# Two ring places reloaded by halves in the expert stage, with attention and key-scaling work moved between engines

### What does this kernel compute?

```python
# D=1024, T=512 tokens, one layer, float32
h = rmsnorm(x) * (1 + sc1) + sh1
q, k, v, feat, gl = split(h @ w_in)
p = exp(s - m); p = p / (sum(p) + exp(sink - m)); att = p @ v     # 8 heads, 128-token blocks, band of 3 blocks
rw = rwkv7_bidir(feat, ...)                                       # chunked scan, needs a triangular inverse
x = x + gt1 * ((sigmoid(gl_a) * (att @ w_a) + sigmoid(gl_r) * (rw @ w_r)) @ w_out)
# expert choice: 16 experts, 64 tokens each, w_gate and w_up (1024 x 2048), w_down (2048 x 1024)
xe = h2[idx]
x = x + scatter(gt2 * gate * ((silu(xe @ w_gate) * (xe @ w_up)) @ w_down))
out = rmsnorm(x)
```

### What does the change do?

Four edits. In the expert stage the first reload of ring places 0 and 1 is split in two halves of 1 MB, each asked for when the first gate products are through that half, and three groups are gathered ahead of these products in place of four. In attention DVE divides the probabilities by their sum ahead of the turning, ACT copies the turned probabilities out of PSUM, and the product with v is made with v as weights, two heads into the two partition halves of a bank, already turned. The copies into `Pc` go from DVE to ACT. The products for `A_` and `LW` are taken direction by direction, with four `shift`s between them.

```diff
+            for r in range(2):
+                for e in range(2):
+                    sp.wait_ge(sem("ring_half" if r == 0 else "ring_used"), e + 1)
+                    src = exp_w_up[0, e, 0:2 * P, :].rearrange("(p r) n -> p r n", p=P)
+                    load(by(ring[e], 2)[:, r, :], src[:, r, :], f"w{2 + e}_in" if r == 0 else f"ring{e}_in")
+            for j in range(RING + 2, PER_PAIR + RING):
+                sp.wait_ge(sem("ring_used"), j - RING + 1)
+                expert_chunk(j // PER_PAIR, j % PER_PAIR)
...
-            gather(0, 4, 0, 4, 2)
-            first_gate(0)
-            gather(0, 4, 4, KC, 2)
+            gather(0, 4, 0, 3, 2)
+            first_gate(0, True)
+            gather(0, 4, 3, KC, 2)
...
-                pe.wait_ge(sem("o_ready"), q + 1)
...
-                    ins = nc.tensor.transpose(bank(7)[:, m * P:(m + 1) * P], o_nat[:, m * P:(m + 1) * P], ident)
...
-                    pe.wait_ge(sem("probs_ready"), n + 1)
+                    pe.wait_ge(sem("probs_scaled"), n + 1)
...
-                        ins = mm(bank(6)[:, h * HD:(h + 1) * HD], pT[n % 2][:, j * P:(j + 1) * P],
-                                 by(v_nat_att, TT)[:, lo + j, (h // 4) * HD:(h // 4 + 1) * HD],
-                                 start=(j == 0), stop=(j == hi - lo - 1))
+                        for h in range(2):
+                            ins = mm(bank(6 + q % 2)[head(h), k * P:(k + 1) * P],
+                                     by(v_nat_att, TT)[:, lo + j, (k // 2) * HD:(k // 2 + 1) * HD],
+                                     pT[(n + h) % 4][:, j * P:(j + 1) * P], start=(j == 0), stop=(j == hi - lo - 1))
...
+                for h in range(4):
+                    prob_exp(h)
+                if q < 3:
+                    gate_out(3 * q + 2)
+                for h in range(HEADS):
+                    if h < 4:
+                        prob_exp(h + 4)
+                    pT_copy(h)
...
-            s(v.tensor_copy(pcv[:, 0], e5[:, 0, :, :, CHUNK - 1]))
-            for st in range(STEPS):
-                s(v.tensor_copy(pcv[:, 1, :, st], e5[:, 1, :, STEPS - 1 - st, 0]))
...
+            shifted_next = EARLY
             for d in range(DIRS):
                 h = slice(d * 2048, (d + 1) * 2048)
+                s(v.tensor_tensor(A_[:, h], A_[:, h], LC[:, h], ALU.mult))
                 s(v.tensor_tensor(A_[:, h], A_[:, h], KKt, ALU.mult))
...
+                shift(shifted_next)
                 s(v.scalar_tensor_tensor(LW[:, h], LW[:, h], -1.0, KKt, ALU.mult, ALU.mult))
+                shift(shifted_next + 1)
+                shifted_next += 2
...
-                    v.tensor_copy(pT[n % 2][:, 0:w], bank(4 + n % 2)[:, 0:w]).then_inc(sem("pT_ready"), 1)
+                for h in range(0, HEADS, 2):
...
+                    s(v.tensor_tensor(ast[:, 5, h:h + 2], ast[:, 4, h:h + 2], ast[:, 3, h:h + 2], ALU.add))
+                    s(v.reciprocal(ast[:, 5, h:h + 2], ast[:, 5, h:h + 2]))
+                    for n in (h, h + 1):
+                        v.tensor_scalar(pv[:, n, 0:w], pv[:, n, 0:w], ast[:, 5, n:n + 1], None, ALU.mult) \
+                            .then_inc(sem("probs_scaled"), 1)
```

More of the change, by code:

```diff
@@ L148, in hybrid_layer @@
         v_nat = at(176, 8 * KB)
-        p_all, pT = at(48, HEADS * 3 * P), [at(60, 3 * P), at(61.5, 3 * P)]
+        p_all, pT = at(48, HEADS * 3 * P), [at(60, 3 * P), at(61.5, 3 * P), at(174, 3 * P), scan_keep[:, 0:3 * P]]
         gate_stage = [at(168 + 2 * n, T) for n in range(3)]
-        o_nat = at(174, T)
         A_low = [at(104, 8 * KB), at(144, 8 * KB)]
@@ L436, in _ @@
             load(gt2_keep, row(3), "late_rows_in")
-            with sp.Fori(0, EPAIRS - 1) as i:
+            for r in range(2):
[6 more added lines that the diff above has]
+                expert_chunk(j // PER_PAIR, j % PER_PAIR)
+            with sp.Fori(1, EPAIRS - 1) as i:
                 for j in range(RING, PER_PAIR + RING):
@@ L710, in _ @@
             pe.wait_ge(sem("A_made"), 8)
-            def heads_turned(q):
-                pe.wait_ge(sem("o_ready"), q + 1)
-                if q:
-                    pe.wait_ge(sem("attT_ready"), q)
-                for m in range(4):
-                    ins = nc.tensor.transpose(bank(7)[:, m * P:(m + 1) * P], o_nat[:, m * P:(m + 1) * P], ident)
-                ins.then_inc(sem("attT_mm"), 1)
             for q in range(TT):
@@ L730, in _ @@
                     gate_products(g0 + 2 * j, g0 + 2 * j + 2)
-                    if q and j == 1:
-                        heads_turned(q - 1)
                 gate_products(g0 + 8, g0 + 8 + ahead)
@@ L744, in transpose_probs @@
                     ins.then_inc(sem("pT_mm"), 1)
[L746 to L751, removed]
+                if q > 1:
+                    pe.wait_ge(sem("attT_ready"), q - 1)
+                for h in range(2):
+                    transpose_probs(h)
+                for k in range(HEADS // 2):
+                    more = (3 if k < doubled else 2)
                     gate_products(g0, g0 + more)
                     g0 += more
-                    if h == 0 and q:
-                        pe.wait_ge(sem("o_ready"), q)
-                    pe.wait_ge(sem("pT_ready"), n + 1)
-                    for j in range(hi - lo):
-                        ins = mm(bank(6)[:, h * HD:(h + 1) * HD], pT[n % 2][:, j * P:(j + 1) * P],
-                                 by(v_nat_att, TT)[:, lo + j, (h // 4) * HD:(h // 4 + 1) * HD],
-                                 start=(j == 0), stop=(j == hi - lo - 1))
-                    ins.then_inc(sem("pv_mm"), 1)
+                    if k < HEADS // 2 - 1:
+                        for h in range(2 * k + 2, 2 * k + 4):
+                            transpose_probs(h)
+                    n = q * HEADS + 2 * k
+                    pe.wait_ge(sem("pT_ready"), n + 2)
+                    for j in range(hi - lo):
+                        for h in range(2):
+                            ins = mm(bank(6 + q % 2)[head(h), k * P:(k + 1) * P],
+                                     by(v_nat_att, TT)[:, lo + j, (k // 2) * HD:(k // 2 + 1) * HD],
+                                     pT[(n + h) % 4][:, j * P:(j + 1) * P], start=(j == 0), stop=(j == hi - lo - 1))
+                            if j == hi - lo - 1:
+                                ins.then_inc(sem("pv_mm"), 1)
             gate_products(100, 104)
-            heads_turned(TT - 1)
             Tv = Tt.rearrange("p (d x t) -> p d x t", d=DIRS, x=32)
@@ L1148, in couple, with widen @@
                     pe.wait_ge(sem(f"ring{(j + e) % RING}_in"), 48 * i + 16 * ((j + e) // RING + 1))
-            def widen(i, kind, kk):
+            def widen(i, kind, kk, first=False):
                 j = 8 * kind + 2 * kk
                 couple(i, j)
+                if j == RING:
+                    for e in range(2):
+                        pe.wait_ge(sem(f"w{2 + e}_in"), 32)
                 for r in range(2):
@@ L1163, in widen @@
                                 ins.then_inc(sem("ring_used"), 1)
+                            elif first and n == 3:
+                                ins.then_inc(sem("ring_half"), 1)
             def narrow(i, kk):
@@ L1187, in half_narrow @@
                     else:
-                        pe.wait_ge(sem(f"w{2 + e}_in"), 32)
+                        pe.wait_ge(sem(f"w{2 + e}_in"), 48)
                 pe.wait_ge(sem("hidT_ready"), 4 * i + kk + 1)
@@ L1203, in x2_placed, with first_gate @@
                     mm(bank(LAST_BANK[t] + n), ident, by(x2, TT)[:, t, n * 512:(n + 1) * 512], start=True, stop=False)
-            def first_gate(i):
+            def first_gate(i, first=False):
                 pe.wait_ge(sem("xe_ready"), 4 * i + 1)
-                widen(i, 0, 0)
+                widen(i, 0, 0, first)
             def pair(i, last):
@@ L1333, in _ @@
                 att_out(n)
+            pcv = Pc.rearrange("p (s d m) -> p d m s", s=STEPS, d=DIRS)
+            e5 = E_.rearrange("p (d m s t) -> p d m s t", d=DIRS, m=PAIRS, s=STEPS)
+            fn(pcv[:, 0], e5[:, 0, :, :, CHUNK - 1], ACT.Copy)
+            for st in range(STEPS):
+                ins = fn(pcv[:, 1, :, st], e5[:, 1, :, STEPS - 1 - st, 0], ACT.Copy)
+                if st == STEPS - 1:
+                    ins.then_inc(sem("Pc_ready"), 1)
             act.wait_ge(sem("v_T"), 1)
@@ L1356, in _, with prob_exp, pT_copy @@
                 fn(ast[:, 3, :], ast[:, 2, :], ACT.Exp).then_inc(sem("sink_exp"), 1)
-                for h in range(HEADS):
+                def prob_exp(h):
                     fn(pv[:, h, 0:nk * P], pv[:, h, 0:nk * P], ACT.Exp, bias=ast[:, 1, h:h + 1],
                        accum_out=ast[:, 4, h:h + 1]).then_inc(sem("probs_ready"), 1)
-                    if h == 2 and q < 3:
-                        gate_out(3 * q + 2)
+                def pT_copy(h):
+                    n = q * HEADS + h
+                    act.wait_ge(sem("pT_mm"), n + 1)
+                    if n >= 4:
```

(38 more changed lines are left out.)

### What does the profiler show before the change?

How to read it: one execution, slowest core, us unless ns; L and a number is a source line. 1 busy time by engine, 2 the same in 40 slices (tenths; PEclk the granted TensorE clock), 3 DMA queues, 4 the chain that set the end, 5 groups by cost and what they waited for, 6 DMA issues and landing times.

```text
span 1559.5 us, 21760 instructions
## 1 busy us (share of the span) xinstructions
PE 1399.8 (90%) x9331; PEld 670.4 (43%) x9331; DVE 465.1 (30%) x801; ACT 206.0 (13%) x403; POOL 39.0 (3%) x45
## 2 busy tenths in 40 slices
PE   5999899999798995999889889889889889889888
PEld 2444445555676644453243343343343343343232
DVE  3799745851235425101201100201200201200102
ACT  2034002211331111110010010010010010010002
POOL 2003030000000000000000000000000000000000
PEclk9999999999899996999999999999999999999999
DMA  9952142262303456799999999999999999999996
GB/s 349 394 171 85 55 109 81 82 171 60 138 4 133 155 216 276 299 428 428 428 429 428 427 430 428 428 429 429 429 427 429 429 429 427 428 429 429 427 425 256
DMA packets 91556, 485.54 MB, mean 311 GB/s; under 512 B 36107, under 2 KB 53597, under 8 KB 62437
## 3 DMA queue, kind: packets, MB, share of 16 engines
q1 hardware_dynamic: 91437, 484.59, 76.4%
q10 hardware_dynamic: 56, 0.01, 0.0%
HBM read 470.93 MB, written 10.50 MB: 309 GB/s over the span
## 4 chain that ended last, share of the span: by engine, by line
PE 57%; DMA 29%; DVE 9%; issue 2%; ACT 1%; SPq 1%; DVEq 0%; PEldq 0%; ACTq 0%
PE psum L1158 14%; DMA arena<-in_exp_w_up_dram 14%; DMA arena<-in_exp_w_gate_dram 13%; PE psum L1173 9%; PE psum L673 6%; PE psum L1139 4%; PE psum L1071 4%; PE psum L585 3%; DMA arena<-in_ada_w_dram 3%; PE psum L994 2%; PE psum L1262 1%; DVE arena L1553 1%; PE psum L758 1%; PE psum L1193 1%; PE psum L804 1%
## 5 line engine op out<-in xcount | busy, mean ns | idle before, releaser
L1158 PE MATMUL psum<-arena 128*64 128x512 f32 x2048 | 471.1, 617 | 82.7 <-DMA arena<-in_exp_w_up_dram 62.3
L1158 PEld LDWEIGHTS psum<-arena 128*64 128x64 f32 x2048 | 164.8, 142 | 382.1 <-issue 381.8
L1173 PE MATMUL psum<-arena 128*64 128x512 f32 x960 | 209.2, 593 | 7.9 <-issue 6.1
L585 PE MATMUL psum<-arena 128*128 128x512 f32 x336 | 147.7, 600 | 8.9 <-DVE arena L1589 7.5
L1173 PEld LDWEIGHTS psum<-arena 128*64 128x64 f32 x960 | 80.7, 137 | 130.7 <-issue 130.5
L673 PE MATMUL psum<-arena 128*128 128x512 f32 x256 | 123.9, 606 | 0.0
L585 PEld LDWEIGHTS psum<-arena 128*128 128x128 f32 x336 | 63.9, 192 | 90.6 <-issue 87.9
L1969 DVE TENSOR_TENSOR arena<-arena,psum 128x512 f32<-128x512 f32 x32 | 19.8, 682 | 266.9 <-PE psum L1158 266.9
L1983 DVE TENSOR_TENSOR arena<-psum,arena 128x1024 f32<-128x1024 f32 x7 | 8.6, 1225 | 252.9 <-PE psum L1173 252.9
L1961 DVE TENSOR_TENSOR arena<-arena,psum 128x512 f32<-128x512 f32 x32 | 19.8, 682 | 167.6 <-ACT arena L1490 167.6
L1481 ACT ACTIVATE arena<-psum,arena 128x128 f32<-128x128 f32 x64 | 24.3, 457 | 325.5 <-PE psum L1139 325.5
(11 more groups left out here) (281 smaller groups left out, 1128.0 us busy)
## 6 DMA issues: line engine op xcount, KB each, us to landing
arena<-in_exp_w_gate_dram SPq DMA_DIRECT2D x64, 2048.0 KB, 25.0
arena<-in_exp_w_up_dram SPq DMA_DIRECT2D x64, 2048.0 KB, 26.8
arena<-in_exp_w_down_dram SPq DMA_DIRECT2D x60, 2048.0 KB, 26.9
arena<-in_ada_w_dram SPq DMA_DIRECT2D x24, 1024.0 KB, 9.5
arena<-in_w_in_dram SPq DMA_DIRECT2D x16, 1024.0 KB, 5.7
arena<-in_exp_w_down_dram SPq DMA_DIRECT2D x8, 1024.0 KB, 27.0
arena<-in_x_dram SPq DMA_DIRECT2D x2, 2048.0 KB, 8.3
gate_pre<-arena SPq DMA_DIRECT2D x16, 256.0 KB, 6.0
```

The costliest lines, as they stand in the source:

```text
L585: ins = mm(bank(b % 4), by(w_ring[g % 2], KC)[:, k, j * P:(j + 1) * P], by(hT, KC)[:, k, :], start=(k == 0), stop=(k == KC - 1))
L1158: ins = mm(bank(4 * kind + n)[e * 64:(e + 1) * 64, :], by(xeT, KC)[:, k, e * 64:(e + 1) * 64], by(ring[(j + e) % RING], 2)[:, r, n * 512:( ...
L1173: ins = mm(bank(4 + n)[e * 64:(e + 1) * 64, :], by(hidT, FBLK)[:, 4 * kk + b, e * 64:(e + 1) * 64], by(ring[(j + e) % RING], 4)[:, b, n * ...
```

### How fast was the old version?

| what | value |
|---|---|
| time, median of 3 runs | 1563.49 us (1562.85 to 1565.43) |
| profiled execution: time, span | 1561.25 us, 1559.5 us |
| PE busy | 1399.8 us (90%) |
| DVE busy | 465.1 us (30%) |
| ACT busy | 206.0 us (13%) |
| POOL busy | 39.0 us (3%) |
| DMA moved in the slices of the expert stage | 427 to 430 GB/s |
| chain of waits: PE, DMA, DVE | 57%, 29%, 9% |

### What was expected?

It took one chain, nearly always on PE, ahead of the experts, then a DMA stream at 428 GB/s. Gains of 9 + 1 + 0 = 10 us gave 1553.5 us; it predicted 1554 us, range 1547 to 1560.

### What happened to the run time?

Change in run time: -0.25%.

| | before | after |
|---|---|---|
| median | 1562.96 us (8 runs, 1560.78 to 1565.43) | 1559.20 us (8 runs, 1558.53 to 1559.80) |
| ratio, 95% interval | | 0.9975 [0.9965, 0.9984] |
| profiled execution: time, span | 1561.25, 1559.5 us | 1559.51, 1557.8 us |
| PE, DVE, ACT busy | 1399.8, 465.1, 206.0 us | 1395.8, 458.3, 218.5 us |
| chain of waits: PE, DMA, DVE | 57%, 29%, 9% | 56%, 30%, 9% |

The kernel is faster by 3.8 us. The two traces are compared by landmarks on PE: the block of the projection that begins, the first 64x64 product for the inverse, the first 32x32 product of the inverse stage, the first gather of the experts, and the end of the second step of gate products. Starts are from the chain of waits or the timeline.

A forecast was written before the change was run, and what follows sets the result against it.

The forecast's parts named there:

- Moving the Pc copies off DVE: Projection stage: 7.5 + 2.0 = 9.5 us gained, all on the chain, less about 0.5 for what DVE may still make late.
- DVE came late because the Pc copies held it: Projection stage: the copies into Pc were said to hold DVE from 142.90 to 157.74 us, 14.8 us.
- a slow block behind PE's wait of 7.54 us: Projection stage: PE's next block took 8.89 us against 6.93 us for each of the four before; 2.0 us counted as gain.
- then falls well ahead of the block that needs it: Projection stage: with the copies costing nothing on ACT, the first shift was to come well before PE's block needing it.
- Attention: Attention stage: savings on products with v and turning by head, against new waits of PE; net 1 us gained.
- The waits: Attention: PE waits for softmax steps before each query block's first turn, and ACT's copies queue; 2 to 3 us per block, 8 in all.
- the products with v: Attention: two heads side by side take about 0.7 instead of 1.2 us per pair; 6 to 8 us over 16 pairs.
- the turning by head: Attention: the turning done head by head goes away, saving some 2 us.
- Reload by halves: Expert stage: reload starts about 4.5 us sooner, but the next chunk still waits for PE's second step; worth 0 to 0.5 us.
- The sum: Whole kernel: projection 9, attention 1 and reload 0 make 10 us gained, ending at 1553.5 us.

### Why was the prediction right in direction and more than twice too large?

The forecast was 10 us and the kernel gained 3.8 us (ratio 0.9975 [0.9965, 0.9984]). The main cause of what was measured is in the projection stage: there the change recovers 5.4 us, and not the 9 us forecast, because DVE's products with both operands in SBUF stood behind POOL, as the copies had done before them. Another 1.9 us is given back in the attention stretch.

**Moving the Pc copies off DVE, 9 us forecast, 5.4 measured.** The step that failed reads "DVE came late because the Pc copies held it". The copies did fill DVE's rows for 14.8 us, but as waits. POOL ran two operations from 142.88 to 156.30 us; the first copy ended with POOL's first operation, and the eight others ended 1.4 us after its second. With POOL held back until DVE was through, and the copies left on DVE, the nine took 1.8 us and the kernel 1553.8 us, 9.2 us less than before. The edit took away the instructions that waited, not what they waited for: the next DVE products inherited the wait (4.07 and 10.80 us against 2.29 alone), the shifts came late, PE stood 2.6 us ahead of the turning of v, and that turning took 5.50 us and not 3.95, as the granted clock was down to 0.50 (1.2 GHz) in it. With POOL held back in the changed kernel too, the two products took 2.29 us each, PE didn't wait there, the clock stayed at 1.00 and the stretch shrank by another 4.2 us. The forecast also counted 2.0 us for a slow block behind PE's wait of 7.54 us, without a cause. That was the clock too: the granted clock was 0.50 from 174 to 180 us there, and wait and slow block are both gone after the change. The Trainium skill states the rule on the page SBUF — State Buffer, section Who interferes with whom: VectorE (DVE) and GpSimd (POOL) share one pair of SBUF ports, whoever issues first holds it for the whole instruction, operations with two SBUF inputs need it beside a GpSimd instruction that reads SBUF, copies can need it, and an operation with at most one SBUF input outside the two-port modes does not. The traces agree, as the durations above show for copies and products, and on the last point too: four DVE products with one operand in PSUM took 2.48 us beside POOL, as without it. The forecast also said that the first shift "then falls well ahead of the block that needs it". That held, since five blocks ran in 34.60 us with no wait; the fourth shift, which the turning of v needs, did not.

**Attention, 1 us gain forecast, 1.9 us loss measured.** Two terms were summed. The waits were sized at 8 us, and PE waited 7.5 us ahead of turnings, against 1.8 us before in the whole stretch, so 5.7 us more. The saving was sized at 6 to 8 us for the products with v and 2 us for the turning by head. The second held: the four turnings by head had taken 0.44 us each, 1.8 us in all. The first is the term that failed. The two partition halves do run together, and a pair of heads holds PE 0.80 us and not 1.22 in the two query blocks that see three key blocks. But the turnings and gate products beside it took slightly longer, so the whole round of a pair (turning, product with v, two gate products) fell only from 3.62 us (two rounds of 1.81) to 3.38 us, 0.24 us over 8 pairs. For the other 8 pairs, which see only two key blocks, the round took 2.94 us after and 2.95 before. So the products with v saved about 1.9 us in all and not 6 to 8, or 3.7 us together with the turning by head. The stretch agrees: it lost 1.9 us with 5.7 us more of waits, so the saving was 3.8 us. With only the projection edit in place, the attention stretch took 142.7 us as before, and the kernel 1556.8 us. Whether all of the 1.9 us lost in this stretch reaches the end isn't shown: with POOL held back, the kernels with the old and with the new attention both took 1553.8 us.

**What the waits in attention were.** Half of them, 3.8 us, stood behind DVE's scaling at the start of a query block, and 3.7 us behind ACT, both as forecast. ACT's copies wait behind a gate copy, which waits for PE's own gate product, issued only after the first turning. With two more gate products issued ahead of the first turning and two fewer behind it, PE's waits fell to 3.1 us, the stretch to 140.2 us, 2.6 us below the kernel before, and the kernel took 1553.3 us.

**Reload by halves, 0 to 0.5 us forecast.** This held. The reload of the first two ring places was asked for 3.7 us after the first gate products began, and not 7.3, but the chunk after it waits for the end of PE's second step of gate products, and PE's work up to there is the same. The DMA engines stood still from 640 to 643 us. From that step's end to the end of the kernel took 915.3 us before and 915.4 us after, and with whole chunks put back in the changed kernel it took 1558.7 us against 1559.2.

**The sum.** In the traces -5.4 + 1.9 = -3.5 us for the edits, against a measured difference of 3.8 us. The part ahead of the edited projection stretch ended between 141.5 and 144.5 us in the seven profiled executions. So single profiles are compared here stretch by stretch and not by their whole span.

### What carries over to other kernels?

Ahead of moving a slow copy from one engine to another, compare its duration per element with a like one, and look at what ran beside it: a row that ends when another engine's row ends can be a wait shown as work, and then the next instruction can inherit it. Here one wait on POOL, which had nothing urgent to do, was worth 9.2 us. A transfer started earlier gained nothing here, as the transfer behind it couldn't start earlier too; and matmuls that only fill time belong ahead of the wait they are to cover.

### What did the runs show that had not been expected?

- A DVE instruction blocked by POOL shows no idle time: eight copies of 128x4 showed as 10.27 us, and take 1.60 us without POOL; a product of 2.29 us showed as 10.80 us.
- It goes the other way too: POOL's product of 128x4096 took 10.76 us where it took 8.83 to 8.85 us otherwise. It began at 150.38 us, while a DVE product ran until 152.46 us.
- On ACT the nine copies into `Pc` took 0.25 + 0.89 us, less than the 1.80 us on an undisturbed DVE.
- Two heads' products of 128 columns in the two partition halves start at the same instant (281.29 us both), and the next pair 0.16 us, then 0.11 us later.
- PE stood still for 2.59 us in one execution and the granted clock then fell to 0.50 (1.2 GHz) for some 3 us; in another it stood still for 2.76 us at the same place and the clock stayed at 1.00. This alone made the turning of v 5.50 or 3.95 us long.
